# A fused hybrid layer on eight cores: tile 1's projections in tile 0's mixer, modulation weight in 24 pieces

### Which function is being tuned?

```python
mod = silu(c) @ w_ada + b_ada                    # six rows of 1024 per sequence
u = rmsnorm(x) * (1 + sc_a) + sh_a
q, f, v, g, p = split(u @ w_in)                  # 5 x 512 columns
o_rec = hgrn2(q, f, v, g)                        # per head: S = diag(f) S + k v^T, chunks of 32, 4 heads
o_pool = pool_mixer(p)                           # means over 2/4/8/16 rows, times w_pool
h = x + gt_a * (concat(o_rec, o_pool) @ w_out)
u = rmsnorm(h) * (1 + sc_m) + sh_m
h = h + gt_m * (square(relu(u @ w_up)) @ w_down) # hidden width 4096
out = rmsnorm(h)
```

### Which lines change?

- The modulation weight comes in 24 pieces of 128x2048. Pieces 8 to 11 make the mixer's gate row, with the weight as the moving operand; a second set of matmuls with the conditioning column repeated 128 times gives sequence 0's row on all partitions, so it isn't read back from HBM for the first sequence.
- f, q, g and p of tile 1 are computed in tile 0's mixer and right after its output projection, with w_in as loaded for tile 0; v stays in the MLP. Tile 0 takes its modulated rows in u2T, tile 1 in ucT. w_in is cast once and kept at tile 0, all ten stores issued by SP after modulation piece 19; the w_up casts wait for them (`cast_` waits for the slot's store). The pieces of w_in hold slots 0 to 9; w_out of tile 0 has places in hidT and in wfb.
- w_pool isn't folded into tile 0's w_out; its transpose maps the pooled rows (`map_tr`, `map_`, `map_ev`). The fold moves to tile 1's w_out, between w_down matmuls, so w_out is cast twice.
- Order in tile 0: f, q, v, p, g; four heads' buffers for logs and scans; head output and mean in banks 0 and 1, so that state matmuls don't wait for a norm. POOL does the four scalings of tile 1's rows; ScalarE does all eight modulations of tile 1.
- `keep` of a piece in the loop stands four pieces later in SP's order, for every tile.

The core of the diff:

```diff
-    wada_d = din("w_ada", [12, 128, 4096])
+    wada_d = din("w_ada", [24, 128, 2048])
...
-        pieces = [("win", 0, i) for i in (2, 0, 3, 1, 4, 5, 6, 7, 8, 9)] + [("wout", 0, i) for i in (1, 0, 3, 2)]
-        pieces += [("win", 1, 2), ("win", 1, 0)]
+        pieces = [("win", 0, i) for i in (2, 3, 0, 1, 4, 5, 8, 9, 6, 7)] + [("wout", 0, i) for i in (1, 0, 3, 2)]
+        first = len(pieces)
         for t in range(NT):
             U = [("wup", t, i) for i in range(16)]
             Dn = [("wdn", t, i) for i in range(16)]
             W = lambda *pcs: [("win", t + 1, i) for i in pcs]
+            if t == 0:
+                pieces += U + [("gate", 0, i) for i in range(4)]
+            elif t + 1 < NT:
...
+                pieces += Dn[:3] + [("wout", t + 1, i) for i in (1, 3)] + Dn[3:5] + [("wout", t + 1, i) for i in (0, 2)] + Dn[5:] \
+                    if t == 0 else Dn[:3] + [("wout", t + 1, i) for i in (1, 0, 3, 2)] + Dn[3:]
...
+            number["win", 1, i] = number["win", 0, i]
+        place = [0, 1, 2, 3, 6, 7, 8, 9, 4, 5, 11, 12, 13, 10] + [(n - first) % 8 for n in range(first, len(pieces))]
...
-            return {"win": 1, "wout": 0, "gate": 0}.get(kind, 1 + pc % 2)
+            return {"win": 0, "wout": 1, "gate": 0}.get(kind, 1 + pc % 2)
...
+            def mod_gate0(i):
+
+                r, half, off = ada_at(i), (i - 8) // 2, (i - 8) % 2 * 256
+                w.wait_ge(ada_l[r], ada_l[r][i])
+                if half == 0:
+                    w.wait_ge(mod_a, mod_a[1, 1, 7])
+                else:
+                    w.wait_ge(gate_d, gate_d[0, "b", half - 1])
                 for k in range(8):
-                    i = e.matmul(V(pb[2 + half], 0, [[1, 512]], n=4), lhsT=V(cact, k * 4, [[1, 4]]),
-                                 rhs=V(hidT, (8 * r + k) * TT, [[1, 512]]), start=k == 0, stop=k == 7)
-                i.then_inc(adap.mark(hb), 1)
+                    e.matmul(V(pb[2], off, [[1, 256]], n=4), lhsT=V(cact, k * 4, [[1, 4]]),
+                             rhs=ada_view(i, k * 256, [[1, 256]]), start=k == 0, stop=k == 7, skip_group_check=True)
+                for k in range(8):
+                    m = e.matmul(V(pb[3], off, [[1, 256]]), lhsT=V(cact, k * 4, [[0, 128]]),
+                                 rhs=ada_view(i, k * 256, [[1, 256]]), start=k == 0, stop=k == 7, skip_group_check=True)
+                m.then_inc(adap.mark(i), 1)
...
+            def map_(g):
+                if g == 0:
+                    w.wait_ge(map_a, map_a["tr"])
+                    w.wait_ge(mask_d, mask_d[0, 3])
+                    w.wait_ge(evict_a, evict_a["k", 0, 3])
+                    w.wait_ge(pool_d, pool_d[0, 3])
+                e.matmul(pb[g][:], lhsT=V(Sbf, 4 * TT + g * 128, [[1, 128]]), rhs=row(u2T, 4 + g), start=True, stop=True).then_inc(
+                    mapp.mark(g), 1)
...
+            map_tr()
             norm_tr(1, 0)
...
+            for i in range(2, 8):
+                mod_cols(i, 0)
+            for h in range(4):
+                f_(0, h)
+            for h in range(4):
+                q_(0, h)
+            for j in range(4):
+                tok_(0, "v", j)
+            tok_(0, "p", 0)
+            tok_(0, "p", 1)
+            scores(0, 0)
+            key_tr(0, 0)
+            tok_(0, "p", 2)
+            tok_(0, "p", 3)
+            scores(0, 1)
+            key_tr(0, 1)
             g_(0, 0)
             g_(0, 1)
+            scores(0, 2)
+            key_tr(0, 2)
             g_(0, 2)
             g_(0, 3)
             scores(0, 3)
             key_tr(0, 3)
+            w.wait_ge(small_l["cbt"], 16)
             for j in range(4):
                 pool_(0, j)
+            for g in range(4):
+                map_(g)
+            state_(0, 0)
+            state_(0, 1)
+            head_out(0, 0)
+            mean_sq(0, 0)
+            state_(0, 2)
+            head_out(0, 1)
+            mean_sq(0, 1)
+            norm_tr(1, 1, (0, 1))
+            state_(0, 3)
+            head_out(0, 2)
+            mean_sq(0, 2)
+            norm_tr(1, 1, (2, 3))
+            mod_gate0(8)
+            mod_gate0(9)
             f_(1, 0)
             f_(1, 1)
+            head_out(0, 3)
+            mean_sq(0, 3)
+            mod_gate0(10)
+            mod_gate0(11)
+            f_(1, 2)
+            f_(1, 3)
+            out_(0, 0, 0)
+            out_(0, 0, 1)
             q_(1, 0)
             q_(1, 1)
+            out_(0, 1, 0)
+            out_(0, 1, 1)
+            w.wait_ge(rs_a, rs_a["l", 0, 3])
+            for i in range(12, 17):
+                mod_cols(i, 1)
+            out_(0, 2, 0)
+            out_(0, 2, 1)
+            q_(1, 2)
+            q_(1, 3)
+            out_(0, 3, 0)
+            out_(0, 3, 1)
+            for i in range(17, 20):
+                mod_cols(i, 1)
+            g_(1, 2)
+            g_(1, 3)
+            norm_tr(2, 0)
+            g_(1, 0)
+            g_(1, 1)
+            for j in range(4):
+                tok_(1, "p", j)
...
+                    fold(1, 0, (2, 3))
+                    down_(t, 0, 3, 0)
+                    down_(t, 0, 3, 1)
+                    fold(1, 1, (0, 1))
+                    down_(t, 0, 3, 2)
+                    down_(t, 0, 3, 3)
+                    fold(1, 1, (2, 3))
+                    down_all(t, 0, 4)
...
+                    if (t, m) == (0, 24):
+                        for i in (8, 9):
+                            w.wait_ge(kept_l[i], 16)
...
+            for g in range(4):
+                map_ev(g)
+            for c in range(4):
+                Sbf_(0, c)
+            osq_(0, 0)
+            Sbf_(0, 4)
+            Sbf_(0, 5)
+            rs_(0, 0)
+            Sbf_(0, 6)
+            Sbf_(0, 7)
+            osq_(0, 1)
+            Sbf_(0, 8)
+            Sbf_(0, 9)
+            rs_(0, 1)
+            mod_even(1, 1, (0, 1))
+            Sbf_(0, 10)
+            mod_even(1, 1, (2, 3))
+            Sbf_(0, 11)
+            osq_(0, 2)
+            Sbf_(0, 12)
+            Sbf_(0, 13)
+            rs_(0, 2)
+            mod_even(1, 1, (4, 5))
+            Sbf_(0, 14)
+            mod_even(1, 1, (6, 7))
+            Sbf_(0, 15)
+            osq_(0, 3)
+            rs_(0, 3)
...
+            for c in range(8):
+                state_(0, c)
+            onorm(0, 0)
+            for c in range(8, 12):
+                state_(0, c)
+            onorm(0, 1)
+            for c in range(12, 16):
+                state_(0, c)
+            onorm(0, 2)
+            gate_add0(0)
+            onorm(0, 3)
+            gate_add0(1)
+            fg_(1, 0)
+            fg_(1, 1)
+            addx(0, 0)
...
+            def ada_(i):
+                r = ada_at(i)
+                if 8 <= i < 11:
+                    w.wait_ge(adap, adap[r])
+                elif 11 <= i < 16:
+                    w.wait_ge(head_d, head_d["dec", 0, 3])
+                elif i >= 16:
+                    w.wait_ge(adap, adap[i - 8 if i < 19 else 15])
+                e.dma_start(out=ada_view(i, 0, [[1, 2048]]), in_=wada_d.ap()[i]).then_inc(ada_l[r].mark(i), 16)
...
+            casts(10, 13)
+            for i in range(8, 11):
+                ada_(i)
+            casts(13, 14)
+            for i in range(11, 16):
+                ada_(i)
+            for j in range(4):
+                w.wait_ge(norm_a, norm_a["r", 1, 1, j // 2])
+                e.tensor_scalar(out=V(xn, j * D, [[1, D]]), in0=row(xh, slots(1)[j], D), scalar1=V(rst, (j // 2) * 4 + j % 2, [[1, 1]]),
+                                scalar2=None, op0=ALU.mult).then_inc(xn_p.mark(j), 1)
+            for i in range(16, 20):
+                ada_(i)
             u0 = number["wup", 0, 0]
             casts(14, u0 + 1)
...
-                    elif stored(pieces[n]):
-                        keep(n)
+                    m = n - 4
+                    if m >= first and casted(pieces[m]) and stored(pieces[m]):
+                        keep(m)
...
+            w.wait_ge(adap, adap[19])
             small("bg1", V(gbc[1], 0, [[1, D]], n=4), bgate_d.ap()[1])
-            gate_keep(0)
+            for n in range(first):
+                if pieces[n][0] == "win":
+                    keep(n)
             u0 = number["wup", 0, 0]
-            loads(0, u0 + 1)
+            loads(first, u0 + 1)
```

More of the change, by code:

```diff
@@ L214, in build_nc @@
         tk_l = [landing("l_tk%d" % i) for i in range(4)]
-        kept_l = [landing("l_kept%d" % i) for i in range(10)]
+        kept_l = [landing("l_kept%d" % i) for i in range(14)]
         def cast(t, dt, off, dims):
@@ L686, in tensor_program @@
                     out_(n, j, 1)
-                for kq in range(3, 5):
+                for kq in range(3 if t > 0 else 5, 5):
                     down_all(t, 0, kq)
@@ L842, in scalar_program @@
             stats(1, 0)
+            w.wait_ge(mapp, mapp["tr"])
+            e.activation(out=row(Sbf, 4), in_=pbb(1, 0, [[1, 512]]), func=AF.Copy).then_inc(map_a.mark("tr"), 1)
             mod_even(1, 0)
-            for h in range(2):
```

(44 more changed lines are left out.)

649 lines of the change are left out of this document (349 added, 300 removed).

### What does the profiler show before the change?

The page is one execution under the profiler, slowest core; times in us unless marked ns, Lnnn a source line. Parts: engine busy times, 40 slices in busy tenths (PEclk is TensorE's granted clock), DMA queues, the critical chain, the costliest instruction groups (busy, mean ns, idle before and its releaser), DMA issues.

```text
span 2875.9 us, 48338 instructions; the slowest of 8 cores (2864.5 to 2875.9 us)
## 1 busy us (share of the span) xinstructions
PE 2735.5 (95%) x16568; PEld 1383.7 (48%) x16568; DVE 1584.5 (55%) x3138; ACT 1470.6 (51%) x2568; POOL 161.3 (6%) x307
## 2 busy tenths in 40 slices
PE   4589998999999999999999999999999999999998
PEld 2345454454544545454454545445454544545443
DVE  1646454465565656555565655556566555656522
ACT  2456365374554627455462745546274554627341
POOL 2011111010000000000000000000000000000000
PEclk9789999999999999999999999999999999999999
DMA  9699879888657657464765856475575657566553
GB/s 173 126 191 185 170 190 230 192 210 230 225 178 227 209 165 252 152 218 171 230 210 165 260 154 212 170 232 200 168 257 154 212 176 238 195 173 216 160 177 109
DMA packets 267534, 558.35 MB, mean 194 GB/s; under 512 B 140304, under 2 KB 140432, under 8 KB 266016
## 3 DMA queue, kind: packets, MB, share of 16 engines
q1 hardware_dynamic: 223808, 392.61, 44.1%
q0 software_dynamic: 43488, 162.65, 23.9%
HBM read 534.80 MB, written 57.70 MB: 206 GB/s over the span
## 4 chain that ended last, share of the span: by engine, by line
PE 87%; DMA 5%; ACT 2%; issue 2%; DVE 2%; SPq 0%; POOL 0%; another core or an unknown queue 0%; ACTq 0%; DVEq 0%; POOLq 0%
PE pb L338 38%; PE pb L531 29%; PE pb L504 8%; PE pb L382 8%; DMA wsl<-wout_s 2%; DMA wsl<-w_down 2%; DMA hidT<-w_ada 1%; PE pb L450 1%; PE pb L463 1%; DVE S L1062 1%; PE pb L430 1%; PE pb L332 1%; ACT pb L774 1%; PE pb L395 1%; PE pb L459 0%
## 5 line engine op out<-in xcount | busy, mean ns | idle before, releaser
L338 PE MATMUL pb<-u2T,wsl 128*128 128x512 bf16 x4096 | 931.0, 379 | 1.0 <-ACT hidT L778 1.0
L531 PE MATMUL pb<-wsl,hidT 128*128 128x512 bf16 x4096 | 897.1, 380 | 5.8 <-DMA wsl<-w_down 3.7
L531 PEld LDWEIGHTS pb<-wsl,hidT 128*128 128x128 bf16 x4096 | 397.6, 98 | 485.0 <-issue 14.1
L338 PEld LDWEIGHTS pb<-u2T,wsl 128*128 128x128 bf16 x4096 | 389.4, 98 | 438.1 <-issue 1.4
L778 ACT ACTIVATE hidT<-pb 128x512 bf16<-128x512 f32 x512 | 302.3, 596 | 254.5 <-DVE pb L985 230.7
L981 DVE TENSOR_TENSOR pb<-pb,gbc 128x512 f32<-128x512 f32 x256 | 177.5, 698 | 370.9 <-PE pb L531 304.4
L338 PE MATMUL pb<-ucT,wsl 128*128 128x512 bf16 x1536 | 346.6, 385 | 9.0 <-ACT ucT L827 4.0
L1062 DVE SCALAR_TENSOR_TENSOR S<-S,decs,pb 128x128 f32<-128x128 f32 x1024 | 287.1, 344 | 53.6 <-DVE S L1062 26.5
L985 DVE TENSOR_SCALAR pb<-pb 128x512 f32<-128x512 f32 x256 | 178.2, 696 | 202.7 <-PE pb L338 202.7
L504 PE MATMUL pb<-wsl,ucT 128*128 128x512 bf16 x1024 | 231.7, 387 | 15.3 <-DMA wsl<-wout_s 15.3
L338 PEld LDWEIGHTS pb<-ucT,wsl 128*128 128x128 bf16 x1536 | 151.8, 99 | 196.0 <-issue 19.6
(11 more groups left out here) (121 smaller groups left out, 2165.9 us busy)
## 6 DMA issues: line engine op xcount, KB each, us to landing
wsl<-wup_s SPq DMA_DIRECT2D x216, 512.0 KB, 6.4
wsl<-wdn_s SPq DMA_DIRECT2D x216, 512.0 KB, 4.1
wsl<-win_s SPq DMA_DIRECT2D x140, 512.0 KB, 4.8
xh<-x POOLq DMA_DIRECT2D x64, 512.0 KB, 6.3
wsl<-wout_s SPq DMA_DIRECT2D x60, 512.0 KB, 3.6
out<-xh POOLq DMA_DIRECT2D x60, 512.0 KB, 6.9
wsl<-w_up POOLq DMA_DIRECT2D x40, 512.0 KB, 13.4
wsl<-w_down POOLq DMA_DIRECT2D x40, 512.0 KB, 13.2
```

Of the source, the lines that this page charges most:

```text
L338: i = e.matmul(pb[bank][:], lhsT=W8(n, k, off, 128), rhs=row(srcT, k), start=k == 0, stop=k == 7)
L531: i = e.matmul(pb[j][:], lhsT=V(hidT, k * TT + j * 128, [[1, 128]]), rhs=W4(n, k % 4), start=k == 0, stop=k == 31)
```

### How long did it take before?

| | before |
|---|---|
| median of 3 runs | 2879.25 us (2874.94 to 2879.62) |
| profiled execution | 2877.51 us |
| its span, slowest core (3) | 2875.9 us; cores 2864.5 to 2875.9 |
| TensorE, VectorE, ScalarE busy | 95%, 55%, 51% |
| granted TensorE clock, mean | 0.98 |

### What was expected?

Bound: TensorE, with idle time at 46 to 196 us and transfers near a second bound in the first MLP. Minus 13, 20.8 and 7, plus 2 and 6.5 give 32 us less, 2847 us; range 2832 to 2866.

### Did it help?

Change in run time: -0.64%.

The changed kernel takes 2862.59 us (median of 6 runs) against 2879.41 us (6 runs of the kernel before beside them). The ratio is 0.9936, with a 95% interval of 0.9924 to 0.9947: about 18 us faster. The forecast was 32 us.

What follows compares the result with a forecast made beforehand.

Steps and rivals of the forecast that it cites:

- the freed state stage: Tile 0's state recurrence: with own banks for head output and mean, updates run from 97 us and end at 118 us.
- POOL's scalings without cost: Tile 1's row scalings in tile 0's state stage: 1.05 to 4.2 us each, taken as nothing, bounds 0 to 17 us.
- the removal of 20.8 + 7 us from the up half: First MLP: moved matmuls save 20.8 us, and of 9.3 us of waits some 2 stay, saving 7.
- The two w_down pieces: First MLP, down half: pieces that filled 7 us until w_out's release are used up before; priced at 1.5 us.
- the transfers: First MLP: new transfer waits add 6.5 us: 2 at the first w_down piece, 3 before the fold, 1.5 behind w_out.
- the count's test on the kernel before: First w_down piece's landing: the same transfer count on the kernel before gives 295.7 us, the row 294.8.
- rival 2: First MLP: stores at 3.15 us each, 18 us more, delay w_down's first piece to 279 us; 2865 us, chance 0.13.
- rival 3: Tile 0's state stage doesn't speed up, VectorE held by POOL or ScalarE's list longer, up to 14 us; 2861 us, chance 0.08.
- Rival 5: Ring of eight slots never refills in the first MLP and tile 1 waits for transfers; slower, 2889 us, chance 0.06.
- rival 1: First MLP has no new wait, the 6.5 us stay away, tile 1 loads gain 6.6; 2834 us, chance 0.14.
- The waits on pieces in tile 1: Tile 1: forecast as before, with 6.6 us of waits on w_out; growth would show the prediction wrong.
- the store order: Tile 1's MLP: stores four pieces later in SP's order; 0 of 6.6 us of w_out waits taken, 6.6 kept for the range.

Runs made afterwards that it cites:

- e1: Changed kernel with logarithms, scans and decays of tile 1's heads 0 and 1 moved into the end of tile 0's mixer; 0.9889 of the kernel before.
- e3: Changed kernel with tile 1's four p tokens computed in the first MLP again; 2856.36 to 2859.82 us, 0.9898 of the kernel before.
- e10: e9 with tile 1's four p tokens back in the first MLP; 2842.26, 2847.32 and 2859.59 us, 0.9891 of the kernel before.
- e2: Changed kernel with one more w_down piece ahead of the norm's transposes in the first MLP; 0.9888 of the kernel before.
- e9: e1 plus earlier logarithms of heads 2 and 3, head 2's scan and activations, two w_down pieces before the norm's transposes, e4's stores; 0.9866 of the kernel before.
- e4: Changed kernel with SP issuing the ten w_in stores before its wait for modulation piece 19; 0.9940 of the kernel before.
- e11: Kernel before with only the later store order, from the second MLP's w_up on; 0.9973 of the kernel before.

### Why was the prediction partly right?

On core 3, tile 2's first projection was forecast at 345.6 us and came at 360.60. The 15.0 us come apart by the forecast's own steps:

| step | forecast | measured | off |
|---|---|---|---|
| first up projection | 183 | 184.08 | +1.1 |
| from there to the first w_down matmul | 77.7 | 88.38 | +10.7 |
| from there to tile 2 | 84.9 | 88.14 | +3.2 |

**Right.** What bounds the start, the freed state stage, dense work from 121 us, POOL's scalings without cost, and the MLP's start (11.7 us earlier, forecast 13). The range of POOL's price, 1.05 to 4.2 us, held 2.82. (The end of the state stage came out by two errors that cancel, as said above.) The Trainium skill (SBUF — State Buffer, "SBUF: two separate sides") makes the port pair that VectorE and GpSimd share an exclusive lock, in cases such as a VectorE instruction with two SBUF inputs. In the rows, the updates at 98.27 us, which fall in POOL's 91.34 to 102.63, take 1.12 us and 0.17 us of gap like those after it: with one operand in PSUM nothing was held up, and the trace agrees with the way the forecast applied the rule. VectorE had no instruction with both inputs in SBUF beside POOL's scalings, so the lock itself was not put to use.

**The step that failed: the removal of 20.8 + 7 us from the up half.** The forecast took the moved matmuls' time as won in full, and of the waits kept only 2 us. It read the old waits and asked which of them go; it did not ask which chain the projections between 199 and 215 us had been covering. With them gone, 10.3 us of new waits appear: 6.2 behind the decay chain, and 4.1 on VectorE's masks and `ktil` between the scores, which the p tokens had covered. The first brings 2.0 us at the low clock with it. Together that is 12.3; less the 2 us of waiting for w_down that did not come, 10.3 of the 10.7 us. e1 takes away the first by moving instructions of ScalarE and VectorE only, and the stage gets 8.2 us shorter; e3 and e10 take away the second by putting p back, and the time stays. The prediction asked this question for other edits (the w_pool transposes lie in a wait, so they are free) and left it out for its largest term.

**The second one: the down half.** The two w_down pieces that the forecast saw used up before w_out (7 us) were priced as a delay of transfers, 1.5 us. They were also the cover of the norm's rows. They cost 4.8 us of waits, and e2 and e9 show it by putting one and two pieces back.

**Oversized: the transfers.** Forecast 6.5 us, 2 of them ahead of the first w_down matmul, measured 3.4 and none there. The count itself can't be called wrong from that, since TensorE came 12 us later than it assumed; with TensorE on time (e9) it is 6.9 us. But the count's test on the kernel before (295.7 against 294.8 us) proves less than it seemed. POOL issued that first w_down cast at 279.4 us, when TensorE released the slot, and so it does in the changed kernel (255.8, landing at 269.2) and in e9 (247.6, landing at 261.7). The landing follows TensorE's pace too, and not the transfers' alone. The measured 2862.6 us is nearer to rival 2 (late stores, 2865) and rival 3 (state stage, 2861) than to the forecast's 2847, so the time alone would have pointed the wrong way. The rows refute both: no wait for the first w_down piece, a state stage that ends on time, and e4, in which earlier stores change nothing. Rival 5 finds nothing in the profile either; rival 1 had the small transfer waits but not the new ones. The waits on pieces in tile 1, a sign of being wrong if they grew, are 10.0 us before and 9.4 after.

**Missed gain: the store order.** It was taken at 0 with 6.6 us kept for the range. Tile 1's MLP got 4.8 us shorter in the changed kernel and 4.1 in e11; 1 to 2.5 are given back in tile 2. The argument for zero (the DMA engines are full then) held for the waits, which hardly change in sum, and failed for the time. The order within a queue decides which piece is late. Here it gathers three waits into one, and w_out's matmuls run at the full clock, 3.1 us less on core 3.

On core 3 the account is: 32.3 forecast at tile 2, less 15.0, is 17.3 won. Tile 1's MLP adds 2.7 (to 546.37 from 566.29), tile 2's gives 3.2 back (727.74 from 744.41), the rest of the span 2.1: 14.6. By the medians of the table it is 13.1, 18.7, 18.6 and 16.8 us at tiles 2, 3, 4 and the end. In the rest, where only the order of the stores changed, the loss of about 2 us stays unexplained.

### What carries over to other kernels?

Before work is moved out of a stretch, read what the other engines do beside it: the moved time is won only up to the slack of the longest dependent chain that it covered, and that chain shows no wait in the old profile just because it is covered. Follow the chain (here table load, logarithm, scan, exponentials, eviction) and sum it against what TensorE has left; moving that chain with the work is part of the edit. Here that, with the norm's cover, was worth 13 us, against 17 for the whole change. Price a wait of TensorE with the slow matmuls behind it, and ask what else an engine's order puts ahead of the instruction that is waited for: moving the logarithms of heads 2 and 3 won nothing. An edit that only reorders a queue deserves its own term.

### What did the runs show of the hardware?

- POOL's scaling of 128x1024 from f32 to bf16 took 2.82 us, 2.7 times ScalarE's 1.05, where either end of the bound had been possible.
- A wait of 6.2 us of TensorE cost 8.2: the 32 matmuls behind it took 5.62 us instead of 3.66, with a granted clock of 0.64 in that stretch. Taking the wait away (e1) gave all 8.2 back.
- Transfer waits of 10.0 us in three places and of 9.8 us in one differ by more than their sum: w_out's 64 matmuls took 17.1 us with them and 13.98 without. Only the order of stores and loads within a queue was changed, with the transferred bytes the same (e11).
